# Splitting the key stage's first weights and tokens during the end of the value stage, and taking the token splits off GpSimd

## The chip, the cores and the metric

The program runs on all 8 cores of one Trainium2 chip. Each core has TensorE (PE, matmuls), VectorE (DVE), ScalarE (ACT), GpSimd (POOL), SyncE (SP, which here only issues transfers) and 16 DMA engines; the engines run their own instruction queues in order and meet at semaphores. The metric is device time in microseconds of the slowest core, over several executions; a profile shows one execution, on its slowest core.

## What is computed

One layer of a streaming encoder for two request groups: 2064 prompt tokens (16 of them meta tokens) and, on each core, 16 sample tokens with a cache of 1024. What matters here is the input projection:

```python
def _project(h, g, w_in, kn_g, kn_b):
    z = _rmsnorm(h, g) @ w_in          # rmsnorm: x * rsqrt(mean(x*x) + EPS) * g
    qa, ka, va, qi, ki, wi, qb, kb, vb = jnp.split(z, cuts, axis=-1)
    ki = _layernorm(ki, kn_g, kn_b)
```

Group A's queries `qa` attend to the top 256 keys, chosen by scores of `qi` and `ki`; group B's `qb` attend to all admissible `kb` in two maps. Then follow an output projection and a feed-forward layer. The layer runs once; every product is close to float32.

## The kernel before

**Split products.** A float32 product is made of three reduced ones: each operand is cut into a high part (ScalarE copies it to the format that TensorE reads fast) and a low part (the rest, by subtraction), and TensorE adds high x high, high x low and low x high. A split is thus one ScalarE copy and one subtraction. The norm's factor per feature, `gain`, is multiplied into the weights at their split; the factor per token is applied to the results.

**Stages.** `project_values` makes values, index keys, queries and index scores, `project_keys` the 1024 columns of `kb`, then `attend_sample`, `attend_prompt` and `feed_forward` run. Each stage is a block that ends in a barrier of all engines, after which its semaphores are cleared.

**End of the value stage.** After 17 token tiles come query blocks k = 4 to 9 (`FIRST` to `QBLK - 1`). TensorE runs a block (24 matmuls of 272 columns, L583), then two or three units of index scores (`units_at(k)`, 4 matmuls of 344 columns, L667; two buffers, so a unit waits for the relu two before it). ScalarE's loop for each k: relus of the previous units (L740), the high half of the next query weights (`split`, L710), the high part of the previous query (`query_high`, L731) and one step of a bisection, a halving (`halve_on_scalar`, L185 to L196: one pass over 1040 scores and two tiny updates). VectorE takes a block (L826), adds the relus to the scores (L884, L887), makes the low halves (L812, L831). POOL issues the sends of queries (L533, L538), SP that of the last one (L426), and waits for its landing (L509).

**Key stage.** Tokens come in 5 groups of 416 with 8 chunks of 128 features, weights in 4 blocks of 8 chunks; a step is one block on one group, 24 matmuls of 416 columns (L1142), 20 steps. `late` holds two weight blocks that were loaded in mid-stage, `DTn` two chunks; all else is loaded in the key stage. ScalarE splits token chunks (L1165) and weights in pieces of 128 columns (L1154); VectorE makes the low parts of the first group (L1206) and of all weights (L1200); GpSimd makes the low parts of the other groups (L1115). A chunk of the next group is split ahead: 3, 2, 1 and 2 chunks in the four steps of a group (`next_chunks`); there are 14 slots, so the last two wait until TensorE has used slots in the group's last step. VectorE takes a step's result times the token's factor (`take`, L1219), SP stores it (L1081), ScalarE makes its high parts (L1173), VectorE and GpSimd one of the two low parts each (`key_low`, L1045). Besides, VectorE and ScalarE run halvings over 2064 far scores (L163 to L173 on VectorE, one for each step to step 16, five of them from step 9 on ScalarE) and ScalarE over 1040 near scores. SP loads a step's chunks after the store of two steps before; there are 5 landing places.

## Time and profile before

| | us |
|---|---|
| median of 3 runs | 785.5 (783.2 to 786.57) |
| the profiled execution | 787.29 |
| its span, slowest core (core 3) | 785.5 |
| spans of the 8 cores | 771.1 to 785.5 |
| busy: PE, DVE, ACT, POOL | 720.0, 513.8, 460.7, 125.7 |
| matmuls of the key stage (L1142) | 480, from 213.9 to 322.4 |

The profile is a page (busy time, the span in slices, the costliest groups) and views of the trace: busy time by stretches, the waits of an engine with what ended them, and a timeline of each engine. The granted clock (PEclk) is TensorE's: 1.00 is 2.4 GHz, 0.50 is 1.2 GHz. The table above is to be read with the page's slices: TensorE is busy nine tenths or more nearly everywhere; the clock falls to 0.8 and 0.6 in the eleventh and twelfth of the 40 slices (196 to 236 us), where the key stage begins.

### The profile page before, as it was taken

What the parts mean: (1) busy time and instruction counts of PE and PEld (TensorE: products, weight loads), DVE (VectorE), ACT (ScalarE), POOL (GpSimd) and SP (SyncE); (2) the same over time, 40 slices, a digit from 0 to 9 for tenths busy, and PEclk for the clock granted to TensorE, in tenths of its full rate; (3) what the DMA queues carried; (4) which work ended last, traced back from release to release, by engine and by line L of the source; (5) the groups of instructions that cost most, each with busy time, mean ns of one, the idle gap of its engine ahead of it and who ended that gap; (6) DMA issues with size and microseconds to landing.
All of it is one profiled execution on the core that took longest, in us unless ns stands there. A gap on an engine that the chain in (4) does not pass through costs nothing. (4 is left out here: it accounts for less than half of the span.)

```text
span 785.5 us, 13108 instructions; the slowest of 8 cores (771.1 to 785.5 us)
## 1 busy us (share of the span) xinstructions
PE 720.0 (92%) x4849; PEld 679.7 (87%) x4849; DVE 513.8 (65%) x995; ACT 460.7 (59%) x838; POOL 125.7 (16%) x234
## 2 busy tenths in 40 slices
PE   4899999999689989786899999997899999999995
PEld 4798999999579879544799899997899999999995
DVE  3656888778769976745768733685657666554542
ACT  5634656698665799782446465765546565544440
POOL 1342222123217656200000000000000000000000
PEclk9899999999869999888989999998899999999997
DMA  8994576344376764471921200001845555665511
GB/s 252 301 314 128 181 231 190 100 149 137 88 217 143 186 155 111 125 199 32 278 55 29 54 1 28 3 1 52 275 164 164 178 170 181 172 183 165 184 55 57
DMA packets 47902, 111.63 MB, mean 142 GB/s; under 512 B 10432, under 2 KB 25088, under 8 KB 47200
## 3 DMA queue, kind: packets, MB, share of 16 engines
q1 hardware_dynamic: 45472, 103.03, 45.6%
q0 software_dynamic: 2368, 7.79, 2.7%
q8 instruction: 38, 0.62, 0.3%
q14 instruction: 24, 0.20, 0.1%
HBM read 96.26 MB, written 13.42 MB: 140 GB/s over the span
## 5 line engine op out<-in xcount | busy, mean ns | idle before, releaser
L627 PE MATMUL vacc<-vw_hi,vhi 128*128 128x352 f32 (+1 forms) x272 | 88.5, 325 | 0.0
L627 PE MATMUL vacc<-vw_lo,vhi 128*128 128x352 f32 (+1 forms) x272 | 87.5, 322 | 0.0
L627 PE MATMUL vacc<-vw_hi,vlo 128*128 128x352 f32 (+1 forms) x272 | 87.5, 322 | 0.0
L2152 DVE TENSOR_TENSOR fw_lo<-fw_raw,fw_hi 128x1024 fp32r<-128x1024 f32 x42 | 51.4, 1224 | 36.7 <-ACT fw_hi L2108 36.7
L1142 PE MATMUL kacc<-kx_hi,kw_hi 128*128 128x416 f32 x160 | 60.2, 377 | 15.6 <-DVE kw_lo L1200 10.5
L2036 PE MATMUL facc<-fa_hi,fw_hi 128*128 128x272 f32 x256 | 74.4, 290 | 0.0
L2036 PE MATMUL facc<-fU_hi,fw_hi 128*128 128x272 f32 x256 | 74.2, 290 | 0.0
L2036 PE MATMUL facc<-fa_hi,fw_lo 128*128 128x272 f32 x256 | 74.1, 289 | 0.0
L2036 PE MATMUL facc<-fU_hi,fw_lo 128*128 128x272 f32 x256 | 74.1, 289 | 0.0
L2036 PE MATMUL facc<-fU_lo,fw_hi 128*128 128x272 f32 x256 | 73.7, 288 | 0.0
L2036 PE MATMUL facc<-fa_lo,fw_hi 128*128 128x272 f32 x256 | 73.7, 288 | 0.0
L2108 ACT ACTIVATE fw_hi<-fw_raw 128x1024 fp32r<-128x1024 f32 x42 | 44.1, 1051 | 34.1 <-PE facc L2036 27.3
L1811 ACT ACTIVATE OT<-pTP 128x512 f32<-128x512 f32 (+1 forms) x64 | 33.9, 555 | 50.8 <-PE pTP L1718 50.4
L1733 PE MATMUL pPV<-pV,OT 128*128 128x64 f32 (+2 forms) x464 | 61.5, 276 | 0.3 <-ACT OT L1811 0.3
L1733 PEld LDWEIGHTS pPV<-pV,OT 128*128 128x128 f32 (+1 forms) x464 | 58.6, 195 | 1.7 <-issue 0.8
L1142 PE MATMUL kacc<-kx_lo,kw_hi 128*128 128x416 f32 x160 | 58.6, 366 | 0.0
L1142 PE MATMUL kacc<-kx_hi,kw_lo 128*128 128x416 f32 x160 | 58.4, 365 | 0.0
L1795 ACT ACTIVATE pX<-pX,pmx 128x1040 f32<-128x1040 f32 (+1 forms) x32 | 50.8, 1588 | 6.8 <-DVE pmx L1853 6.8
L2152 DVE TENSOR_TENSOR fw_lo<-S_all,fw_hi 128x1024 fp32r<-128x1024 f32 x29 | 35.4, 1225 | 24.0 <-ACT fw_hi L2108 23.9
L627 PEld LDWEIGHTS vacc<-vw_hi,vhi 128*128 128x128 f32 (+1 forms) x272 | 49.8, 183 | 0.9
L627 PEld LDWEIGHTS vacc<-vw_lo,vhi 128*128 128x128 f32 (+1 forms) x272 | 49.9, 183 | 0.8
L627 PEld LDWEIGHTS vacc<-vw_hi,vlo 128*128 128x128 f32 (+1 forms) x272 | 49.8, 183 | 0.8
(290 smaller groups left out, 1938.9 us busy)
## 6 DMA issues: line engine op xcount, KB each, us to landing
fw_raw<-w_blocks SPq DMA_DIRECT2D x42, 512.0 KB, 3.7
S_all<-w_blocks SPq DMA_DIRECT2D x30, 512.0 KB, 3.6
DTn<-x_groups SPq DMA_DIRECT2D x40, 208.0 KB, 4.1
vraw<-x_tiles SPq DMA_DIRECT2D x16, 512.0 KB, 4.3
vx_row<-x SPq DMA_DIRECT2D x16, 512.0 KB, 5.2
values<-vz POOLq DMA_DIRECT2D x16, 352.0 KB, 3.6
keys<-late SPq DMA_DIRECT2D x20, 208.0 KB, 2.7
pV<-values SPq DMA_DIRECT2D x4, 1024.0 KB, 14.8
```

Of the source, the lines that this page charges most:

```text
L627: mm = pe.matmul(acc[u % 3][0:rows, 0:HALF_Z], xs[i % 2][:, c, 0:rows], ws[:, c, cols], start=(c == 0 and j == 0), stop=(c == DC - 1 and j ...
L1142: mm = pe.matmul(acc[s % 4][:, 0:TG], ws[:, b, c, :], xs[i % XR][:, :], start=(c == 0 and j == 0), stop=(c == DC - 1 and j == 2))
L1733: mm = pe.matmul(pv[:, 0:size], PTr[n % 3][0:rows, j - 4 * k, :], V[0:rows, j, a:a + size], start=(j == 0), stop=(j == nb[t] - 1))
L1795: act.activation(X[g % XB][:, 0:n_of[t]], X[g % XB][:, 0:n_of[t]], ACT.Exp, bias=mx[:, g % 4, k:k + 1], scale=-1.0, accum_out=sm[:, g % 4: ...
L1811: act.activation(PTr[n % 3][0:rows, 0:size, :], TP[bank_use[("p", n)] % 2][0:rows, 0:size, :], ACT.Copy).then_inc(s_pt, 1)
L2036: mm = pe.matmul(acc[u % ACC][:, 0:T], w[s % WR][:, c, :], a, start=first and i == 0, stop=last and i == 2)
L2108: act.activation(w_hi[s % WR][:, :, :], w_raw[s % RAW], ACT.Copy).then_inc(s_whi, 1)
L2152: dve.tensor_tensor(w_lo[s % WR][:, :, :], w_raw[s % RAW], w_hi[s % WR][:, :, :].bitcast(F32), ALU.subtract).then_inc(s_wlo, 1)
```

## The change

The key stage's first work is done at the end of the value stage. `shared_area` lays the key stage's tiles over tiles of the value stage that are no longer used there. After the last value tile SP loads two weight blocks, then chunks 0 to 2, 3 to 5, and the other two weight blocks; chunks 6 and 7 go to `DTn` as chunks 0 and 1 did. Between the query blocks ScalarE and VectorE split weight blocks 0 and 1 (whole, 1024 columns) and chunks 0 to 5. `gain` multiplies the tokens at their split and not the weights. SP issues the sends of all late queries, POOL none of them. The three last score units come ahead of the last query block on TensorE. The landing of the last query is waited for in the key stage. There, VectorE makes all token low parts, ahead of its take, and GpSimd both key low parts of 18 steps and one of a 19th; weight blocks 2 and 3 are split whole.

```diff
+X_READY = 6
+W_READY = 2
...
+        TOKENS_AT = {3: range(0, 2), 4: range(2, 4), 5: range(4, 6)}
...
-            def send_last_queries(k):
+            def send_queries(k):
+                sp.wait_ge(*taken(query_use(k)))
+                sp.dma_start(qS[ORDER[k]], QF[k % QBUF][:, 2 * P:OWN])\
+                    .then_inc(s_tail[k % 2] if k < QBLK - 1 else s_out[1], 16)
                 sp.wait_ge(s_qlo, k + 1)
                 sp.wait_ge(s_qhi, k + 1)
                 for t in range(2):
                     sp.dma_start(qT[k - QI_BLOCKS, t], OUT[k % 2][:, :, t * P:(t + 1) * P].bitcast(F32))\
-                        .then_inc(s_ql, 16)
+                        .then_inc(sent(k)[0], 16)
...
+            sp.wait_ge(s_acc, tile_use(TILES - 1, 1) + 1)
+            for b in range(W_READY):
+                sp.dma_start(kw_raw[:, b], w_keys[:, b]).then_inc(s_kw[b], 16)
+            for c in range(X_READY):
+                if c == X_READY // 2:
+                    send_queries(FIRST)
+                    sp.wait_ge(s_zst[0], 16 * ((TILES + 1) // 2))
+                    sp.wait_ge(s_zst[1], 16 * (TILES // 2))
+                    sp.wait_ge(s_il, last_unit[0] + 1)
+                    sp.wait_ge(s_slo, TILES)
+                sp.dma_start(landed[f"x_raw{c}"][:, :], x_groups[group_place(0), c]).then_inc(s_kx[c], 16)
+            send_queries(FIRST + 1)
+            for b in range(W_READY, KBLK):
+                sp.dma_start(kw_raw[:, b], w_keys[:, b]).then_inc(s_kw[b], 16)
             sp.wait_ge(near.s_pick, 1)
             for c in range(X_EARLY):
-                sp.dma_start(DTn[:, c * TG:(c + 1) * TG], x_groups[group_place(0), c]).then_inc(s_late, 16)
-            send_last_queries(QBLK - 1)
+                sp.dma_start(DTn[:, c * TG:(c + 1) * TG], x_groups[group_place(0), X_READY + c]).then_inc(s_late, 16)
+            for k in range(FIRST + 2, QBLK):
+                send_queries(k)
...
             for k in range(FIRST, QBLK):
+                for u in units_at(k) if k == QBLK - 1 else ():
+                    index_unit(u)
                 query_block(k)
...
-                for u in units_at(k):
+                for u in units_at(k) if k < QBLK - 1 else ():
                     index_unit(u)
...
+            def key_weights_high(b):
+                act.wait_ge(s_kw[b], 16)
+                act.wait_ge(s_acc, tile_use(TILES - 1, 1) + 1)
+                act.activation(kw_hi[:, b], kw_raw[:, b], ACT.Copy).then_inc(s_kwhi, 1)
+
+            def key_tokens_high(c):
+                act.wait_ge(s_kx[c], 16)
+                act.activation(key_tiles[f"x_hi{c}"][:, :], landed[f"x_raw{c}"][:, :], ACT.Copy,
+                               scale=gain_sb[:, c:c + 1]).then_inc(s_kxhi, 1)
...
                     choice.halve_on_scalar(act, near, 2 * (TILES - NEAR_FROM) + k - FIRST - 1)
-            for u in units_at(QBLK - 1)[:2]:
+                if 2 <= k - FIRST < 2 + W_READY:
+                    key_weights_high(k - FIRST - 2)
+                for c in TOKENS_AT.get(k - FIRST, ()):
+                    key_tokens_high(c)
+            for u in units_at(QBLK - 1):
                 relu(u)
             query_high(QBLK - 1)
-            for u in units_at(QBLK - 1)[2:]:
-                relu(u)
...
+                if 2 <= k - FIRST - 1 < 2 + W_READY:
+                    key_weights_low(k - FIRST - 3)
+                for c in TOKENS_AT.get(k - FIRST - 1, ()):
+                    key_tokens_low(c)
+            for u in units_at(QBLK - 1):
+                add_scores(u)
             take_query(QBLK - 1)
             query_low(QBLK - 1)
-            for u in units_at(QBLK - 1):
-                add_scores(u)
+            for c in TOKENS_AT.get(QBLK - 1 - FIRST, ()):
+                key_tokens_low(c)
...
-    POOL_STEPS = STEPS - 1
+    POOL_STEPS = (STEPS - 2, STEPS - 1)
...
-            for s in range(POOL_STEPS + 1):
-                for i in next_chunks(s):
-                    split_x(i)
...
+            for s in range(STEPS):
+                if s == 0:
+                    pool.wait_ge(s_out[0], 32)
+                    pool.wait_ge(s_out[1], 16)
+                for u in range(2):
+                    if s < POOL_STEPS[u]:
+                        key_low(pool, s, u, s_klo[u])
+                        pool.wait_ge(s_klo[u], s + 1)
...
-                    if b == 0:
-                        pe.wait_ge(s_xlo, i + 1)
-                    if g == 0:
-                        pe.wait_ge(s_wlo, s * DC + c + 1)
+                    if b == 0 and i >= X_READY:
+                        pe.wait_ge(s_xlo, splits_before(i + 1))
+                    if g == 0 and b >= W_READY:
+                        pe.wait_ge(s_wlo, b - W_READY + 1)
...
+            for i in range(X_READY, DC):
+                split_x(i)
+            for b in range(W_READY, KBLK):
+                split_w(b)
             for s in range(STEPS):
+                for i in next_chunks(s):
+                    split_x(i)
                 take(s)
```

The new VectorE functions mirror ScalarE's: `key_weights_low` subtracts a block's high half, `key_tokens_low` makes `x_raw * gain - x_hi` in one operation, and so does `split_x` of the key stage.

## Rows read from the trace of the kernel before

**Rows 1.** Busy us by stretch: PE, PEld, DVE, ACT, POOL (instructions), clock, DMA, GB/s.
```profile
core 3: us, PE busy (x) PEld busy (x) DVE busy (x) ACT busy (x) POOL busy (x), PEclk, DMA share, GB/s
178.00:188.00 10.00, 9.11 (x71) 8.85 (x70) 7.96 (x12) 6.61 (x14) 3.06 (x5) 1.00 0.62 194
188.00:207.10 19.10, 18.26 (x131) 17.41 (x130) 16.66 (x23) 17.87 (x35) 8.70 (x14) 1.00 0.17 51
207.10:213.95 6.85, 0.00 (x1) 0.03 (x1) 4.07 (x7) 2.32 (x6) 0.62 (x2) 0.67 0.27 77
213.95:229.50 15.55, 11.90 (x31) 9.60 (x32) 9.72 (x30) 9.64 (x29) 0.00 (x0) 0.50 0.90 257
229.50:284.00 54.50, 52.16 (x274) 50.66 (x272) 51.51 (x70) 37.96 (x78) 34.85 (x31) 1.00 0.66 164
284.00:292.00 8.00, 5.23 (x18) 4.41 (x19) 4.26 (x6) 7.80 (x15) 5.33 (x6) 0.79 0.53 136
292.00:322.40 30.40, 30.35 (x161) 29.61 (x159) 19.15 (x28) 27.79 (x53) 16.57 (x15) 1.00 0.42 107
```

**Rows 2.** What TensorE waited for, 170 to 335 us: total us, times, longest.
```profile
PE kacc L1142 <- DVE kw_lo L1200: 10.5, 3, 6.8
PE kacc L1142 <- POOL kx_lo L1115: 5.1, 5, 1.7
```

**Rows 3.** VectorE's timeline, two takes: start, us, operation, out<-in, shapes, count.
```profile
304.21 0.59 DVE L1219 TENSOR_TENSOR late<-kacc,late 128x416 f32<-128x416 f32 x1 [0.15 <-PE kacc L1142]
...
308.76 0.59 DVE L1219 TENSOR_TENSOR late<-kacc,late 128x416 f32<-128x416 f32 x1 [3.11 <-PE kacc L1142]
```

**Rows 4.** ScalarE's timeline: start, us, operation, out<-in, shapes, count, idle time before.
```profile
188.03 1.06 ACT L710 ACTIVATE vhi<-vx_row 128x1024 fp32r<-128x1024 f32 x1
...
189.46 1.15 ACT L185 ACTIVATE vjunk<-S_all,choice_v 128x1040 int8<-128x1040 f32 x1
...
191.35 1.36 ACT L740 ACTIVATE vR<-vLG 128x688 f32<-128x688 f32 x2
...
205.41 1.38 ACT L740 ACTIVATE vR<-vLG 128x688 f32<-128x688 f32 x2
...
212.37 0.55 ACT L1165 ACTIVATE kx_hi<-DTn 128x416 fp32r<-128x416 f32 x1 [3.11 <-PEq L79]
...
270.91 0.55 ACT L1165 ACTIVATE kx_hi<-DTn 128x416 fp32r<-128x416 f32 x1 [1.49 <-DMA DTn<-x_groups]
...
284.47 0.99 ACT L1165 ACTIVATE kx_hi<-DTn 128x416 fp32r<-128x416 f32 x2
```

**Rows 5.** Busy time and clock of one microsecond after TensorE stopped; columns as before.
```profile
209.00:210.00 1.00, 0.00 (x0) 0.00 (x0) 0.97 (x2) 0.26 (x1) 0.00 (x0) 0.71 0.74 220
```

**Rows 6.** TensorE's timeline: a query block's first matmul, its score units, a restart.
```profile
197.28 0.29 PE L583 MATMUL vacc<-vxq_hi,vhi 128*128 128x272 f32 x1
...
200.30 1.42 PE L667 MATMUL vLG<-vKI,vQI 128*128 128x344 f32 x8
...
223.97 0.69 PE L1142 MATMUL kacc<-kx_hi,kw_hi 128*128 128x416 f32 x1 [2.52 <-DVE kw_lo L1200]
```

**Rows 7.** VectorE's timeline: the value stage's last operation, then the key stage.
```profile
207.50 2.74 DVE L887 SCALAR_TENSOR_TENSOR S_all<-vR,vW,S_all 128x688 f32<-128x688 f32 x3
...
213.72 0.59 DVE L1206 TENSOR_TENSOR kx_lo<-DTn,kx_hi 128x416 fp32r<-128x416 f32 x1
...
246.12 2.36 DVE L163 TENSOR_SCALAR_CACHE_REDUCE kjunk<-S_all,choice_v 128x2064 int8<-128x2064 f32 x1
...
248.93 0.59 DVE L1219 TENSOR_TENSOR late<-kacc,late 128x416 f32<-128x416 f32 x1
249.55 1.39 DVE L1045 TENSOR_TENSOR K<-late,K 64x416 fp32r<-64x416 f32 x1
...
263.34 0.58 DVE L1219 TENSOR_TENSOR late<-kacc,late 128x416 f32<-128x416 f32 x1
...
290.50 0.58 DVE L1045 TENSOR_TENSOR K<-late,K 64x416 fp32r<-64x416 f32 x1
```

**Rows 8.** GpSimd's timeline beside VectorE's 249.55 row.
```profile
249.41 1.08 POOL L1115 TENSOR_TENSOR kx_lo<-DTn,kx_hi 128x416 fp32r<-128x416 f32 x1 [1.60 <-issue]
```

More of the change, by code:

```diff
@@ L73, in key_group, with overlay, shared_area @@
     return slice(a, a + TG)
+def overlay(ctx, nc, tiles):
+    return {name: ctx.enter_context(nc.sbuf_tensor(name, shape, dt, side="right")) for name, shape, dt in reversed(tiles)}
+def shared_area(ctx, nc):
+    wide = [("w_hi", [P, DC, ZCOLS], F32R), ("w_lo", [P, DC, ZCOLS], F32R), ("z0", [P, ZCOLS], F32), ("z1", [P, ZCOLS], F32),
+            ("KIS", [P, SKEYS], F32R), ("stack", [P, 2, 2, DH], F32)] + [(f"x_row{i}", [P, D_MODEL], F32) for i in range(3)]
+    key_tiles = [("kw_hi", [P, KBLK, DC, P], F32R), ("kw_lo", [P, KBLK, DC, P], F32R)]
+    key_tiles += [(f"x_{part}{i}", [P, TG], F32R) for i in range(SLOTS_IN_AREA) for part in ("hi", "lo")]
+    key_tiles += [("far_junk8", [P, 2112], I8)]
+    landing = [("kw_raw", [P, KBLK, DC, P], F32)]
+    for i in range(X_READY):
+        landing += [(f"beside{i}", [P, TG], F32), (f"x_raw{i}", [P, TG], F32)]
+    landing += [("above", [P, 2 * TG * (SLOTS_IN_AREA - X_READY) + 2112 // 4], F32)]
+    with ExitStack() as passing:
+        at_values = overlay(passing, nc, wide)
+    with ExitStack() as passing:
+        landed = overlay(passing, nc, landing)
+    return at_values, landed, overlay(ctx, nc, key_tiles)
 def free_semaphores(nc, sems):
```

188 lines of the change are left out of this document (89 added, 99 removed).

## The prediction, made before the changed kernel ran

> **What bounds the kernel now.** I read the busy time by stretch first, then what TensorE waits for, then the timelines of single engines. TensorE is 92% busy over the span, so a stage is worth looking at only where it stands or runs at half clock. That is around the change from the value stage to the key stage. From 188 to 207.1 TensorE is busy for 18.3 of 19.1 us and ScalarE for 17.9; the stage's tail is full on both. It then stands for 6.85 us, and from 213.95 to 229.5 does only 31 matmuls at a granted 0.50 (1.2 of 2.4 GHz) with the DMA engines 90% busy: tokens and weights are loaded and split while TensorE waits for them [rows 1]. The waits say the same: 10.5 us for the low parts of the key weights, 6.8 us of it the first wait, and 5.1 us in five pieces for low parts of tokens that GpSimd makes [rows 2].
>
> How much is there to win? VectorE takes two step results 4.55 us apart (304.21, 308.76) where TensorE sets the pace [rows 3]; a step has 24 matmuls, so one costs 0.19 us at full clock. The 31 before 229.5 are worth 5.9 us: the stage runs as if it had begun at 229.5 - 5.9 = 223.6 at full speed. The other 449 (480 less 31) would take 85.1 us and take 92.9 (to 322.4). So 7.8 us are lost after the start: 2.5 in 229.5 to 284, 4.6 in 284 to 292, nothing worth naming in 292 to 322.4 (counts times 0.19, [rows 1]).
>
> **The change, part by part.** My sum keeps one order: when the value stage ends, when TensorE is up to speed, what it loses on the way, what follows it.
>
> *ScalarE's work in the tail.* Added are two high halves of weights of 128x1024, the form of a query split (1.06 us), and six high halves of tokens, a pair at 0.99: 2.1 + 3.0 = 5.1 us [rows 4]. The tail's loop on ScalarE is two or three relus (a pair 1.36), a split, a query's high part and a halving, which takes from 189.46 to 191.35 [rows 4]. With TensorE 96% busy beside it there are two bounds. If the 5.1 us fill gaps, TensorE ends as now; if they don't, every relu after them comes 5.1 us later, and TensorE, which may run only two score units ahead of the relus, stops. ScalarE's gaps lie ahead of the added work: 3.4 us from 178 to 188, 1.2 in the 19.1 us after [rows 1]. So I take the second. My paper schedule puts the relu now at 205.41 [rows 4] at 210.8 (5.1, and 0.3 for a relu and a query's high part that meet a late producer); bounds 208.5 and 212.5.
>
> *The new order at the tail's end.* The last query block now comes after the last three score units. The third of these waits for that relu (0.68 us, to 211.5). TensorE has then stood since about 207.7, 3.8 us. It stopped at 207.1 in the kernel before and its clock fell between 209 and 210 (mean 0.71 there) [rows 5]. After short stops a mean of 0.79 over 284 to 292 is 3.4 us at half clock; it stayed at 0.50 all through 213.95 to 229.5, the last 5.5 us of it (from 223.97) without a stop [rows 1, 6]. So the unit (0.7 us at full clock, half the 1.42 us row) and some 11 of the block's 24 matmuls (197.28 to 200.30 at full clock, 3.0 us [rows 6]) run at half clock: the block ends at about 217.3. Take, high and low part of 272 columns are under 0.6 each by the 416-column rows, 1.5 in all; two token low parts of 0.59 follow on VectorE [rows 7]: 220. SP's sends of the last query lie beside them, and nobody waits any longer for their landing here. From VectorE's last end (207.50 + 2.74) to the first instruction of the key stage (212.37) were 2.1 us [rows 4, 7]; I keep them: the key stage begins at 222.0 instead of 212.4. The tail grows by 9.6 us; bounds 4 (gaps absorb, clock stays up) and 11.
>
> *VectorE and the queues in the tail.* VectorE adds two weight low parts and six of tokens; by column count from the 0.59 row [rows 7], 1.45 and 0.59 each, 6.4 us at most. Four of the six token parts and both weights lie in time that VectorE would wait for ScalarE's later relus; the last two I have counted. They cost their full 6.4 us if ScalarE is less late than I think. Twenty-odd DMAs move: POOL's sends of queries 4 to 8 go to SP, behind loads of weights and tokens. What is queued behind SP's new waits are only later loads, needed in the key stage; TensorE waits for none of them, and a query's output buffer is wanted two blocks later. Nothing, with 0 to 1 us as bounds. The 1 MB load of key weights in mid-stage moves to a time when the DMA engines are 17% busy [rows 1]: nothing.
>
> *The key stage's start.* No wait of 6.8 us, no broken start. TensorE has two weight blocks and six chunks; chunks 6 and 7 are split while it works at 18 matmuls of half clock. It loses only half of its time at low clock: 3.4 us by the case of 284 to 292, 5.5 as the most, so 1.7 to 2.7; I take 2.2. It is then as if begun at 224.2, against 223.6: the start alone is worth minus 0.6 us. All of the stall's disappearance is paid for in the tail.
>
> *The key stage's course.* GpSimd had 12 operations per group of four steps (eight token low parts, four key low parts); it now has eight key low parts. VectorE swaps four key low parts for eight token low parts. Its step is a halving, 246.12 to 248.93 (2.81), a take (0.59) and two token parts (1.18 at most): 4.58 against TensorE's 4.55 [rows 3, 7]. That is a tie until step 8; later half of the halvings are ScalarE's, as now. The factor as a per-partition multiplier I price at nothing, from below and above by 0.1 us per token part (same columns, same passes). Against VectorE stands that two more passes of 2.36 us [rows 7] lie in steps 0 and 1, so that it is about 3 us behind TensorE at step 2. It may be 4 behind: TensorE wants chunk 6 of a new group 18 matmuls (3.4 us) into it, and VectorE splits it just before its take. The excess stalls TensorE. What is added by GpSimd: a key low part took 0.58 us while GpSimd was idle (290.50) and 1.39 (249.55) beside a GpSimd operation that began at 249.41 and took 1.08 [rows 7, 8]. Started 0.14 us after that, it would end at 249.41 + 1.08 + 0.58 = 251.07 if it waited it out; it ended at 250.94. I take 0.35 us of this per step, as the halving's last update meets GpSimd's second operation, 2 us by step 8. So stalls of 2.5 us in all instead of 7.8; bounds 0 and 7. What was late in 284 to 292, chunks queued behind key parts on GpSimd, is gone: VectorE makes a pair in 1.2 us.
>
> The Trainium skill (SBUF — State Buffer, Who interferes with whom) has a rule that speaks against this part: a VectorE instruction with two SBUF inputs and a GpSimd instruction that reads SBUF exclude each other, and the later one blocks until the earlier is done. By that rule the trace agrees, with the 1.39 us against 0.58. By it, the eight moved operations meet the lock as the four key low parts did; the sum would then be 785, the second rival below.
>
> *The end.* After TensorE's last matmul VectorE has three key low parts instead of four: minus 0.6 us [rows 7].
>
> **Sum.** 224.2 + 480 x 0.19 (91.2) + 2.5 = 317.9 against 322.4: minus 4.5; with the end, minus 5.1. All later stages move along. Span 785.5 becomes 780.4, the profiled execution's 787.29 becomes 782.2. The median shown, 785.5, is 1.8 us under that execution, so I forecast **780.5 us**; with the bounds of its own terms (stalls 1 to 4, tail +8 to +11) 777 to 784.
>
> **Rivals.**
> - *The tail hides the work.* ScalarE's additions meet gaps, and TensorE never stops as long as after 207.1, so that its clock holds: 2.1 us less at the last block, 2.5 fewer stalls as the shorter tail leaves VectorE less behind. For it: TensorE itself is at 96% there, some of it could wait. Against: ScalarE's rows are back to back. 780.5 - 4.6 = 776, down to 773.
> - *The lock makes VectorE the pace.* If all twelve two-input operations of a group (eight token parts, four updates) meet GpSimd at 0.35 us each, a group costs VectorE 4 x 4.58 + 4.2 = 22.5 against 18.2; over the six steps from 2 to 8 that is 6.4 us on top of 3, so 5.4 over the allowed 4, and two stops long enough to lower the clock (1.6): stalls of 7 instead of 2.5. 785: no change. For it 1.39 against 0.58; against it, GpSimd has a third fewer operations.
> - *Slower: a loop through VectorE's order.* VectorE now splits a step's chunks before its take, and SP loads chunks only after the take two steps back. A take at 263.34 was followed by its third chunk's high half at 270.91 [rows 4, 7]: 7.6 us; with that half (0.55), the low part (0.59) and the take (0.59) 9.3 less overlap of 0.6, under two steps of TensorE (9.1). If ScalarE's two halvings (about 4.7 us) stand ahead of that high half in most steps, it is 10.5: 1.4 us for each of 9 pairs, 12.6, less the 2.5 already counted: 780.5 + 10.1 = 790.5. It makes the kernel slower than now from about 9.9 us per two steps (7.5 spread over 9 pairs). Against it: TensorE may be four steps ahead of a take.
> - *The change doesn't do what it says*: blocks ready but TensorE kept by something else at the start (a barrier longer than 2.1 us). It would show as idle time beyond 2.1; I give it no share of its own, as nothing there waits for a transfer.
>
> **How the numbers follow.** Forecast 0.45, hidden tail 0.25, lock 0.17, loop 0.13. Range 773 to 788: it leaves out most of the loop and the ends of the others. A measurement tells about 0.5% from no change, 3.9 us: under 781.6 is faster, over 789.4 slower. The forecast's own spread lies 65% under 781.6 (0.29), the hidden tail all of it (0.25), the lock a sixth (0.03): 0.57. Slower: most of the loop, 0.11. The rest, 0.32, is no change.
>
> **What would show it.** A first key matmul 8 to 11 us later than now, with no wait behind it but a clock of 0.50 for 3.4 to 5.5 us; two stops of TensorE of 3 us or more in the tail, both for a relu; no wait for GpSimd's token parts; VectorE's takes trailing TensorE by 3 to 5 us at steps 2 to 8; TensorE's last key matmul at about 318. The forecast is wrong if the tail grows by less than 6 us, or if stalls of the key stage exceed 5 us.

## The result, and the profile after

The changed kernel took 791.05 us (median of 8 runs) against 785.86 for the kernel before beside it; the ratio is **1.0061 [1.0042, 1.008]**: slower by 0.6%, where 780.5 and faster was forecast. The profiled execution took 788.57 us (span 786.6, core 0).

For this case and the experiments I cut the path of each core at three places of the trace: from ScalarE's last scaling of value results to the end of the value stage's last matmul (**tail**), on to the first key matmul (**gap**), on to the first matmul of the next stage (**key stage**). The table has means over the cores of one execution whose mean granted clock was 0.95 or more; where there was none it has all eight (marked *). Ratios leave out executions in which one die (cores 0 to 3, 4 to 7) was over 1% slower than the other or the time over 1.5% above the kernel's fastest; where too few were left there is none.

| kernel | cores | tail | gap | key stage | sum | ratio to before |
|---|---|---|---|---|---|---|
| before | 7 | 28.6 | 6.9 | 111.1 | 146.6 | |
| changed | 8 | 39.7 | 4.5 | 107.0 | 151.3 | 1.0061 [1.0042, 1.008] |
| take_first | 6 | 39.1 | 4.5 | 105.2 | 148.9 | 1.0039 [0.9984, 1.0094] |
| chunks_first | 6 | 39.3 | 4.5 | 104.7 | 148.6 | 1.0046 [0.9959, 1.0132] |
| units_last | 2 | 34.7 | 5.6 | 107.3 | 147.6 | |
| raw_only | 6 | 33.8 | 7.7 | 105.8 | 147.3 | |
| raw_units_last | 8* | 30.5 | 7.3 | 107.7 | 145.4 | 1.0035 [1.0016, 1.0055] |
| raw_units_last_take_chunks | 2 | 29.6 | 7.4 | 103.9 | 140.8 | 1.0031 [1.0013, 1.0048] |
| units_last_take_chunks | 8* | 34.3 | 5.6 | 107.2 | 147.1 | 1.0059 [1.0038, 1.0079] |
| gpsimd_parts | 8 | 39.4 | 4.5 | 100.0 | 143.9 | 0.9984 [0.9956, 1.0012] |
| no_factor | 8 | 39.5 | 4.5 | 105.1 | 149.2 | 1.0029 [0.9999, 1.0059] |
| blank_parts | 8 | 39.4 | 4.5 | 102.6 | 146.6 | 0.998 [0.9956, 1.0004] |
| blank_no_factor | 8 | 39.4 | 4.5 | 101.0 | 144.9 | |
| blank_no_factor_take | 8 | 39.2 | 4.5 | 100.0 | 143.7 | 0.9931 [0.9882, 0.9981] |
| scaled_weights | 6 | 41.5 | 4.5 | 100.5 | 146.5 | 1.0021 [0.9976, 1.0067] |
| scaled_units_last | 2 | 37.6 | 5.0 | 101.4 | 144.0 | 1.0124 [1.0083, 1.0166] |
| raw_scaled | 8 | 31.7 | 7.3 | 101.7 | 140.7 | 0.993 [0.9903, 0.9957] |

Cores of one execution differ: the changed kernel's key stage takes 103.7 to 110.1 us, which leaves some 0.7 us (a standard error) on a mean of eight. The experiments also ran on four chips. Differences of 1 to 2 us between rows are hardly beyond that.

The sum grew by 4.7 us, about the whole of the measured 5.2. Tail and gap grew by 8.7, the key stage shrank by 4.1. On these places the forecast comes to: first key matmul at 222.0 (core 3, before 213.95: +8.05); next stage's first matmul 5.1 earlier, at 321.8 instead of 326.9; so a key stage of 99.8 instead of 112.9.

The busy time by stretch of the changed kernel, core 0, answers to [rows 1]:
```profile
core 0: us, PE busy (x) PEld busy (x) DVE busy (x) ACT busy (x) POOL busy (x), PEclk, DMA share, GB/s
188.00:200.50 12.50, 8.98 (x67) 8.70 (x65) 10.18 (x13) 12.37 (x23) 0.99 (x2) 1.00 0.85 165
200.50:217.10 16.60, 12.22 (x60) 11.64 (x61) 13.99 (x18) 12.10 (x22) 0.00 (x0) 0.71 0.33 99
217.10:223.67 6.57, 2.05 (x15) 1.86 (x13) 2.07 (x4) 0.46 (x2) 0.04 (x1) 0.76 0.15 41
223.67:251.50 27.83, 24.07 (x114) 22.98 (x114) 20.54 (x27) 12.94 (x22) 8.88 (x7) 0.92 0.52 146
251.50:258.00 6.50, 6.19 (x24) 5.98 (x25) 6.43 (x10) 4.73 (x10) 2.29 (x2) 0.74 0.83 190
258.00:293.00 35.00, 32.21 (x169) 31.11 (x168) 31.69 (x44) 25.85 (x49) 15.44 (x15) 1.00 0.64 162
293.00:299.00 6.00, 5.71 (x15) 4.96 (x16) 3.10 (x5) 5.87 (x12) 1.17 (x1) 0.50 0.56 143
299.00:330.00 31.00, 30.82 (x160) 29.82 (x158) 19.37 (x30) 28.08 (x52) 15.72 (x14) 0.99 0.40 109
```
And what TensorE waited for (170 to 335 us), beside [rows 2]:
```profile
PE vLG L717 <- ACT vR L804: 7.9, 3, 4.0
PE kacc L1215 <- DVE x_lo L1276: 6.2, 3, 3.2
PE kacc L1215 <- PEq L106: 4.5, 1, 4.5
...
PE kacc L1215 <- DVE kx_lo L1276: 1.1, 2, 0.9
```
ScalarE is busy 12.37 of 12.5 us where the splits are, and TensorE now waits 7.9 us for relus. The broken start is gone (the 4.5 is the barrier), but 7.3 us of waits for token low parts have come, now from VectorE (6.5 in the mean of the cores, 3.6 to 7.7), and each of the two long ones is followed by a stretch at low clock: 24 matmuls in 251.5 to 258, 15 in 293 to 299, where full speed does 34 and 32. The tail's two stops, and the last block at half clock, in TensorE's timeline:
```profile
200.55 1.31 PE L717 MATMUL vLG<-vKI,vQI 128*128 128x344 f32 x4 [3.57 <-ACT vR L804]
...
213.11 1.52 PE L717 MATMUL vLG<-vKI,vQI 128*128 128x344 f32 x4 [4.04 <-ACT vR L804]
214.42 0.43 PE L633 MATMUL vacc<-vxq_hi,vhi 128*128 128x272 f32 x1
```

How VectorE came to be late, in its timeline on core 0 (start, us, operation):
```profile
232.07 1.21 DVE L1276 SCALAR_TENSOR_TENSOR x_lo<-DTn,gain,x_hi 128x416 fp32r<-128x416 f32 x2 [3.91 <-ACT x_hi L1237]
...
239.05 1.22 DVE L1276 SCALAR_TENSOR_TENSOR kx_lo<-DTn,gain,kx_hi 128x416 fp32r<-128x416 f32 x2 [2.12 <-ACT kx_hi L1237]
240.18 0.58 DVE L1289 TENSOR_TENSOR late<-kacc,late 128x416 f32<-128x416 f32 x1
240.68 2.74 DVE L178 SCALAR_TENSOR_TENSOR S_all<-DTf,S_all 128x2064 f32<-128x2064 f32 x1
...
247.67 0.58 DVE L1289 TENSOR_TENSOR late<-kacc,late 128x416 f32<-128x416 f32 x1
...
250.76 0.43 DVE L200 SCALAR_TENSOR_TENSOR choice_v<-choice_v,choice_widths 128x1 f32<-128x1 f32 x1
251.11 1.20 DVE L1276 SCALAR_TENSOR_TENSOR x_lo<-DTn,gain,x_hi 128x416 fp32r<-128x416 f32 x2
```
in ScalarE's, for the same chunks:
```profile
231.39 1.18 ACT L1237 ACTIVATE x_hi<-DTn,gain 128x416 fp32r<-128x416 f32 x2 [4.68 <-DMA DTn<-x_groups]
...
238.37 1.18 ACT L1237 ACTIVATE kx_hi<-DTn,gain 128x416 fp32r<-128x416 f32 x2 [5.27 <-DMA DTn<-x_groups]
```
and in SyncE's, which issues the loads (`DTf` is the 1 MB of far distances, `DTn` the chunks):
```profile
225.43 0.43 SPq L1154 DMA_DIRECT2D DTf<-dist_late  x1
225.90 0.54 SPq L1148 DMA_DIRECT2D late<-rinv  x1
226.49 2.19 SPq L1143 DMA_DIRECT2D DTn<-x_groups  x2
```
In steps 0 and 1 VectorE stands 3.91 and 2.12 us for chunks that have not landed, with the takes queued behind. The take of step 2 comes at 247.67; chunks 14 and 15, at 251.11, end TensorE's wait of 3.2 us. Seven of the eight cores stop there, for 1.8 to 3.2 us.

The second long stop has another cause, in ScalarE's, VectorE's and TensorE's timelines:
```profile
283.43 2.02 ACT L212 ACTIVATE far_junk<-S_all,choice_v 128x2064 int8<-128x2064 f32 x1 [0.70 <-DVE choice_v L200]
...
286.19 1.11 ACT L212 ACTIVATE knear_junk<-S_all,choice_v 128x1040 f32<-128x1040 f32 x1
...
288.08 0.63 ACT L1237 ACTIVATE x_hi<-DTn,gain 128x416 fp32r<-128x416 f32 x1
```
```profile
288.74 0.65 DVE L1276 SCALAR_TENSOR_TENSOR x_lo<-DTn,gain,x_hi 128x416 fp32r<-128x416 f32 x1 [2.89 <-ACT x_hi L1237]
...
292.60 2.03 DVE L1276 SCALAR_TENSOR_TENSOR x_lo<-DTn,gain,x_hi 128x416 fp32r<-128x416 f32 x2
```
```profile
293.29 0.71 PE L1215 MATMUL kacc<-x_hi,kw_hi 128*128 128x416 f32 x1 [2.58 <-DVE x_lo L1276]
```
A far and a near halving stand on ScalarE ahead of a chunk's high half. VectorE waits 2.89 us for that half, with a take and a halving of its own queued behind, so its next two chunks are late. All eight cores stop in step 12 so, for 1.6 to 2.6 us, after VectorE stood 2.9 to 3.7 us. What this order costs by itself no run here shows.

What an operation takes is in the groups by line (232 to 325 us; count, busy us, mean ns):
```profile
L1276 DVE SCALAR_TENSOR_TENSOR x_lo<-DTn,gain,x_hi 128x416 fp32r<-128x416 f32 x22 | 17.6, 836 | 14.7 <-ACT x_hi L1237 14.7
L1276 DVE SCALAR_TENSOR_TENSOR kx_lo<-DTn,gain,kx_hi 128x416 fp32r<-128x416 f32 x10 | 7.8, 809 | 2.1 <-ACT kx_hi L1237 2.1
L200 DVE SCALAR_TENSOR_TENSOR choice_v<-choice_v,choice_widths 128x1 f32<-128x1 f32 x11 | 5.2, 473 | 0.4
L1237 ACT ACTIVATE x_hi<-DTn,gain 128x416 fp32r<-128x416 f32 x22 | 13.3, 635 | 12.9 <-DMA DTn<-x_groups 12.9
L1132 POOL TENSOR_TENSOR K<-late,K 64x416 fp32r<-64x416 f32 x34 | 40.8, 1201 | 59.3 <-ACT K L1246 57.8
```
A token low part takes 0.83 us on VectorE (0.59 forecast), a halving's update 0.47 (0.22 in the forecast's 2.81), a high part 0.635 on ScalarE (0.55 in [rows 4]).

### The profile page after: what moved, and what is told of

Its sections match the earlier page's. It is cut to its first block and busy times, and to the rows that moved or that the text cites. A ratio compares the mean times of both kernels' runs of the same rounds, so it can differ in the third digit from the quotient of the medians.

```text
span 786.6 us, 13033 instructions; the slowest of 8 cores (775.2 to 786.6 us)
## 1 busy us (share of the span) xinstructions
PE 715.7 (91%) x4849; PEld 676.8 (86%) x4849; DVE 514.9 (65%) x981; ACT 458.2 (58%) x810; POOL 100.5 (13%) x204
## 5 line engine op out<-in xcount | busy, mean ns | idle before, releaser
L677 PE MATMUL vacc<-w_hi,vhi 128*128 128x352 f32 (+1 forms) x272 | 88.7, 326 | 1.4 <-DVE z L920 1.4
L677 PE MATMUL vacc<-w_hi,vlo 128*128 128x352 f32 (+1 forms) x272 | 87.7, 322 | 0.0
L677 PE MATMUL vacc<-w_lo,vhi 128*128 128x352 f32 (+1 forms) x272 | 87.7, 322 | 0.0
L1883 ACT ACTIVATE OT<-pTP 128x512 f32<-128x512 f32 (+1 forms) x64 | 33.8, 554 | 49.1 <-PE pTP L1790 48.8
L1215 PE MATMUL kacc<-x_hi,kw_hi 128*128 128x416 f32 x120 | 44.9, 375 | 10.8 <-DVE x_lo L1276 6.2
L1132 POOL TENSOR_TENSOR K<-late,K 64x416 fp32r<-64x416 f32 x37 | 44.1, 1191 | 63.0 <-ACT K L1246 61.3
L677 PEld LDWEIGHTS vacc<-w_hi,vhi 128*128 128x128 f32 (+1 forms) x272 | 49.8, 183 | 2.7 <-DVE z L920 1.7
L677 PEld LDWEIGHTS vacc<-w_lo,vhi 128*128 128x128 f32 (+1 forms) x272 | 49.8, 183 | 0.8
L677 PEld LDWEIGHTS vacc<-w_hi,vlo 128*128 128x128 f32 (+1 forms) x272 | 49.8, 183 | 0.8
L2108 PEld LDWEIGHTS facc<-fa_lo,fw_hi 128*128 128x128 f32 x256 | 48.3, 189 | 0.0
```

The lines of the kernel that those rows point to most:

```text
L677: mm = pe.matmul(acc[u % 3][0:rows, 0:HALF_Z], xs[i % 2][:, c, 0:rows], ws[:, c, cols], start=(c == 0 and j == 0), stop=(c == DC - 1 and j ...
L1132: engine.tensor_tensor(K[other, 2 * b + u, key_group(g)], KF[s % 3][part, :], K[part, 2 * b + u, key_group(g)].bitcast(F32), ALU.subtract) ...
L1215: mm = pe.matmul(acc[s % 4][:, 0:TG], ws[:, b, c, :], xs[i % XR][:, :], start=(c == 0 and j == 0), stop=(c == DC - 1 and j == 2))
L1883: act.activation(PTr[n % 3][0:rows, 0:size, :], TP[bank_use[("p", n)] % 2][0:rows, 0:size, :], ACT.Copy).then_inc(s_pt, 1)
L2108: mm = pe.matmul(acc[u % ACC][:, 0:T], w[s % WR][:, c, :], a, start=first and i == 0, stop=last and i == 2)
```

## The experiments

Theory O: late chunks, in VectorE's order, cost the key stage. T: the tail alone costs. L: VectorE is simply full. Lines are those of the changed kernel unless said.

**take_first and chunks_first.** The first takes a step's result ahead of the splits; the second issues two loads earlier.
```diff
             for s in range(STEPS):
+                take(s)
                 for i in next_chunks(s):
                     split_x(i)
-                take(s)
```
```diff
+            for i in next_chunks(1):
+                load_x(i)
             sp.dma_start(DTf[:, :], dist_late).then_inc(s_dt, 16)
...
-                for i in next_chunks(s + 1):
+                for i in next_chunks(s + 1) if s > 0 else ():
```


> VectorE takes a step's result first and splits the next group's chunks behind it; all else as in the changed kernel (791.05 us, 1.0061 of the kernel before). Theory O (VectorE's order with late chunks): in the changed kernel VectorE stood 3.91 and 2.12 us ahead of the takes of steps 0 and 1 for chunks that had not landed, and was 5.8 us behind TensorE at step 2; here the takes do not wait for chunks, the split of chunks 14 and 15 comes no later than TensorE wants it, and the waits of TensorE for token low parts in the key stage (6.2 us in 3 in the changed kernel) fall below 3 us; the next stage starts 3 to 5 us earlier, 786.5 to 788, ratio to the kernel before 1.001 to 1.003. Theory T (the tail alone): the key stage is not what costs; waits only move, 790 to 792, 1.005 to 1.008. Theory L (VectorE is full, whatever its order): chunks now come later by a take and a halving, stalls grow, 792 to 796.

> SyncE issues the loads of chunks 11 and 12 ahead of the 1 MB load of far distances and of the second broadcast of reciprocals; all else as in the changed kernel. Theory O (late chunks at the start): ScalarE's wait of 5.27 us for chunk 11 ends 4 to 5 us earlier, the take of step 1 at about 236 instead of 240.2, VectorE's lag at step 2 about 2 to 3 us instead of 5.8, and the stall of 3.16 us at 251.8 is under 1: 787 to 789, ratio 1.002 to 1.004. Theory T (the tail alone): 790 to 792. Theory L (VectorE is full): the lag is made by its own work, the stall moves by less than 1 us: 790 to 792 too, but with the wait for the DMA gone.

Both shorten the key stage, by 1.8 and 2.3 us, and the tail, which they do not touch, not by more than 0.6. In sum that is 2.4 and 2.7: under the 3 to 5 that O gave for the first, within its 2 to 4 for the second. The ratios are too wide to decide; TensorE's waits inside the key stage say more. In the mean of the table's cores they are 6.5 us in the changed kernel (2.5 before step 8, 4.0 from there on), 6.1 in take_first (2.9 and 3.1) and 5.5 in chunks_first (0.7 and 4.8), here on core 0 of chunks_first:
```profile
PE kacc L1217 <- DVE x_lo L1278: 3.4, 3, 1.9
PE kacc L1217 <- DVE kx_lo L1278: 0.6, 1, 0.6
```
So earlier loads take most of the early stop away, as O has it. The order does not: with the take first, VectorE comes to chunks 14 and 15 later, as L said, and TensorE still stops for them, for 2.1 to 3.0 us; what take_first saves lies from step 8 on. The late chunks are real, but not the whole cause.

**units_last and raw_only.** The old order of block and units, on ScalarE and VectorE too; no splits in the tail.
```diff
-                for u in units_at(k) if k == QBLK - 1 else ():
-                    index_unit(u)
                 query_block(k)
...
-                for u in units_at(k) if k < QBLK - 1 else ():
+                for u in units_at(k):
...
```
```diff
-                if 2 <= k - FIRST < 2 + W_READY:
-                    key_weights_high(k - FIRST - 2)
-                for c in TOKENS_AT.get(k - FIRST, ()):
-                    key_tokens_high(c)
...
+            split_w(0)
+            for i in range(DC):
+                split_x(i)
+            for b in range(1, KBLK):
+                split_w(b)
...
```


> The tail's end in the order of the kernel before: the last query block ahead of the last three score units; added splits, loads and the key stage as in the changed kernel. Theory T (the tail pays: the last query block runs after a stop, at a low clock, and only because it stands behind a late relu): TensorE fills its wait for the relu with the block, the first key matmul comes 2 to 4 us earlier than 224.0 (mean of the cores), 787 to 789, ratio 1.002 to 1.004. Theory S (the added splits alone set the tail's end, whatever stands last): 223.5 to 225, 790 to 792. If the tail gets shorter but the end of the kernel doesn't move, the key stage's start is bound by the late chunks (theory O): first key matmul early, next stage's first matmul still at 331.

> The loads of weights and chunks stay in the tail, but none of its splits: ScalarE and VectorE split a weight block, then eight chunks, then the other blocks at the start of the key stage; order of the last query block as changed. My account: without 5.1 us of splits on ScalarE TensorE's two waits for relus in the tail (3.57 and 4.04 us) vanish, and the key stage starts 6 to 8 us earlier than 224.0, at 216 to 218; there TensorE waits about 2 us for the first split and then follows ScalarE's 0.55 us and VectorE's 0.6 us a chunk against 0.57 of its own (three matmuls of 0.19) at full clock, so 2 to 4 us are given back. The next stage starts 3 to 5 us earlier: 786 to 788, ratio 1.000 to 1.003. Rival O (late chunks and VectorE's lag bind the key stage, whenever it begins): with more splits at its start VectorE is later still, the whole gain of the tail is given back as waits for token low parts, 790 to 793.

The order is worth 3.9 us of tail and gap: the tail is 34.1 to 34.7 on all eight cores of that run, against 39.1 to 40.4. The splits are worth 5.9 us of tail (3.5 us of waits for relus are left on core 0, as the block still stands last), of which 3.2 come back as the wait for the first split, more than the 2 I expected. So raw_only's first key matmul comes 2.7 us earlier and not 6 to 8; the next stage starts 4.0 earlier, within the 3 to 5, as the key stage shrank by 1.2. Theory T holds for the tail, but not for the missing 7 us of the key stage.

**raw_units_last, and the earlier edits on top.** Both tail edits in one, then take_first and chunks_first added, then those added to units_last.

> Loads in the tail, no splits there (as in the run raw_only), and the last query block again ahead of the last three score units. Counted from ScalarE's last scaling of values to the next stage's first matmul, mean of the undisturbed cores: before 146.6 us (tail 28.6, gap 6.9, key stage 111.1), changed 151.3 (39.7, 4.5, 107.0), raw_only 147.3 (33.8, 7.7, 105.8). Theory T (splits ahead of relus and the new order lengthen the tail, each by itself): the tail is the old 28.6 to 30, the gap 8 to 9 (raw_only's 3.2 of first splits on top of 5.6), the key stage 105 to 107: 142 to 146, that is 1 to 4.5 us under before; ratio 0.995 to 1.000. Rival D (3.4 MB of loads and the sends moved to SyncE's queue hold up the tail): the tail stays at 32 or more though neither the splits nor the order are there, with waits for a DMA: 146 to 149, ratio 1.000 to 1.004.

> As raw_units_last, and VectorE takes a step's result before it splits the next group's chunks, and SyncE issues the loads of chunks 11 and 12 ahead of the 1 MB load of far distances. Theory O (late chunks in VectorE's order cost the key stage; 2.4 us by take_first, 2.7 by chunks_first, counted to the next stage's first matmul): both mend the same lag, so 2 to 4 us less than raw_units_last: 139 to 143 against before's 146.6; 779 to 783 us, ratio 0.991 to 0.997. Rival L (VectorE is full with eight token low parts a group): nothing beyond raw_units_last, 142 to 146.

> The splits stay in the tail as changed; the last query block ahead of the last score units; takes before splits; chunks 11 and 12 loaded first. If the three effects add (order 3.9 in tail and gap, the key stage 2 to 4): 151.3 less 6 to 8, 143.5 to 145.5 against before's 146.6; 781 to 785 us, ratio 0.995 to 1.000. If VectorE is full (rival L), the earlier key stage only finds VectorE later: 146 to 148, ratio 1.000 to 1.003.

The tail is 30.5 and 29.6 us: with both tail edits nearly all of the growth is gone. The 1 to 2 us left I put down to loads and sends, which no run takes away alone (rival D's 32 is not reached in the mean). The sums of the first two runs lie where they were expected, the ratios, forecast at 1.000 or less, do not. The third run, whose tail is that of units_last, missed both; its 147.0 is where rival L has it. But in it and in the first all eight cores were granted 0.81 in the key stage (rows under the last heading), so that neither key stage compares with the others. A ratio goes by the slowest core, and in every execution of the three at least two cores had a mean clock near 0.93 or less; I take that for the reason why the ratios stayed above 1. The two cores of the second run that kept the clock have a key stage of 103.9, 3.1 under the changed kernel's.

**gpsimd_parts.** Who makes the parts, undone; the factor of the chunks from the seventh on is left out with it, and no split stands ahead of VectorE's takes any more.
```diff
-    POOL_STEPS = (STEPS - 2, STEPS - 1)
+    POOL_STEPS = (0, STEPS - 1)
...
+                for i in next_chunks(s):
+                    split_x(pool, i)
+                if 0 < s <= POOL_STEPS[1]:
...
+                    key_low(pool, s - 1, 1, s_klo[1])
```


> GpSimd makes the token low parts of the later groups and one key low part of each step, VectorE the other, as in the kernel before; tail and preparation as changed. It leaves out the norm's factor of the token chunks from the seventh on. This is the swap of work between GpSimd and VectorE undone alone. Theory O (late chunks in VectorE's order cost the key stage): VectorE no longer stands for chunks, its takes of steps 0 and 1 come at 231 to 236, but GpSimd's part returns the pieces of before (5.1 us in five): key stage 104 to 106 instead of 107.0. Rival G (GpSimd's twelve operations a group are what stalls TensorE, as my prediction had it): key stage 107 to 111, total 151 to 155, ratio 1.006 to 1.011.

The key stage takes 100.0 us, 7.0 less, below both theories. TensorE's waits on core 0:
```profile
PE kacc L1224 <- POOL kx_lo L1192: 0.7, 2, 0.4
PE kacc L1224 <- POOL x_lo L1192: 0.4, 1, 0.4
```
GpSimd's chain, which I had blamed for before's pieces, stalls TensorE for 1.1 us in all (1.3 in the mean). The change's swap, with the factor and the order that go with it, is itself the loss. The next two runs ask by which part.

**no_factor and blank_parts.** The factor left out; GpSimd writes without reading.
```diff
-                act.activation(x_hi[i % XR][:, :], x_raw[raw_slot(i)], ACT.Copy,
-                               scale=gain_sb[:, i % DC:i % DC + 1]).then_inc(s_xhi, 1)
+                act.activation(x_hi[i % XR][:, :], x_raw[raw_slot(i)], ACT.Copy).then_inc(s_xhi, 1)
...
```
```diff
-                        key_low(pool, s, u, s_klo[u])
+                        key_blank(s, u)
...
+                pool.memset(K[(1 - u) * DH:(2 - u) * DH, 2 * b + u, key_group(g)].bitcast(F32), 0.0).then_inc(s_klo[u], 1)
```


> As the changed kernel, but from the seventh token chunk on ScalarE and VectorE split without the norm's factor (left out); VectorE still makes the low parts, GpSimd the key low parts. The run gpsimd_parts, which changed both, brought the key stage from 107.0 to 100.0 us. Theory P (who makes the parts): the factor is worth its 0.09 us per high part on ScalarE (0.634 against 0.545) and nothing on VectorE, key stage 105.5 to 107. Theory F (the factor, as a per-partition multiplier, is what costs): key stage 100 to 103, VectorE's token low parts at about 0.6 us instead of 0.87.

> As the changed kernel, but in place of its key low parts (left out in all steps but the last) GpSimd writes zeros of the same shape, so that it reads nothing from SBUF. Theory K (GpSimd's reads beside VectorE's two-input operations lengthen these): VectorE's token low parts fall from 0.87 to 0.58 to 0.65 us, its halvings' updates from 0.47 to 0.4, and the key stage from 107.0 to 101 to 104. Theory Q (the order on VectorE and the late chunks, whatever an operation takes): the parts may be short, but VectorE still stands for the chunks of steps 0 and 1 and is late at step 2: key stage 104.5 to 107.

Groups by line of blank_parts, core 0, same stretch:
```profile
L1282 DVE SCALAR_TENSOR_TENSOR x_lo<-DTn,gain,x_hi 128x416 fp32r<-128x416 f32 x22 | 13.4, 647 | 16.9 <-ACT x_hi L1243 16.9
...
L200 DVE SCALAR_TENSOR_TENSOR choice_v<-choice_v,choice_widths 128x1 f32<-128x1 f32 x12 | 2.6, 219 | 0.4
...
L1195 POOL MEMSET K<- 64x416 f32 x37 | 16.3, 440 | 82.2 <-ACT K L1252 79.8
```
and of no_factor:
```profile
L1275 DVE TENSOR_TENSOR x_lo<-DTn,x_hi 128x416 fp32r<-128x416 f32 x22 | 14.7, 705 | 14.4 <-ACT x_hi L1237 14.4
...
L1237 ACT ACTIVATE x_hi<-DTn 128x416 fp32r<-128x416 f32 x22 | 11.6, 545 | 11.9 <-DMA DTn<-x_groups 11.8
```
With GpSimd busy but reading nothing, the low part falls from 836 to 647 ns and the update from 473 to 219, and the key stage by 4.4 us: theory K. GpSimd is also busy for less time here (16.3 us against 40.8), but within one kernel the two cases stand side by side: over the eight cores of the changed kernel, from 8 us into the stage on, 96 low parts that met no GpSimd operation took 643 ns in the mean and 147 that met one 851; 77 that met a write of blank_parts took 648. What stays in blank_parts are 4.2 us of waits, 3.0 of them from step 8 on. no_factor's 105.1 lies between its two theories. The factor is worth 1.9: some 0.06 us on VectorE (647 against 0.59) and 0.09 on ScalarE a chunk (635 against 545). The Trainium skill (ScalarE: Activation LUTs, What ACT_TABLE_LOAD costs) gives some 93 ns for each per-partition pointer operand; the trace agrees, with 90. The Trainium skill (SBUF — State Buffer, Who interferes with whom) says that a VectorE instruction with two SBUF inputs contends with a GpSimd instruction that reads SBUF, not with one that only writes it. The trace agrees with that rule on both halves, with 851 and 648 ns.

A long operation alone does not stop TensorE. In gpsimd_parts a halving's update takes 690 ns on core 0, longer than in the changed kernel, but only VectorE's takes stand behind it, and TensorE may be four steps ahead of a take.

**Do the shares add up?** blank_no_factor joins the two, blank_no_factor_take adds the order of take_first.

> blank_parts and no_factor together: GpSimd writes zeros in place of its key low parts, and from the seventh chunk on tokens are split without the factor (both left out); VectorE still splits ahead of its take. Alone they brought the key stage from 107.0 to 102.6 and 105.1 us. Theory one lag (each edit only shortens the same lag of VectorE, which is worth no more than 7 us): 100 to 101.5. Theory sum: 107.0 - 4.4 - 1.9 = 100.7 and, with the order still to come, less than 99 in the next run.

> As blank_no_factor (the same parts left out), and VectorE takes a step's result before it splits. Theory one lag: no more than gpsimd_parts gave, 99.5 to 100.5, with TensorE's waits for token low parts under 1 us; what is left over 91.2 us of full speed is the start at low clock, the stage's end and its barrier. Theory sum: 98 to 99.

The key stage takes 101.0 and 100.0 us: 6.0 of the 6.3 that the two gave singly, then 1.0 of the 1.8 for the order. That is the theory "one lag", worth 7 us, reached from either side: the parts back with GpSimd (100.0), or VectorE without contention, factor and order (100.0). That the two are equal to 0.1 is chance. TensorE's waits are 2.9 us in blank_no_factor_take, not under the 1 that I expected, against 1.3 in gpsimd_parts; from the last key matmul to the next stage the first takes 3.9 and the second 5.2.

**Versions that compute everything.** The factor goes back into the weights, by GpSimd in the tail, and the token parts to GpSimd as in gpsimd_parts: scaled_weights with the tail as changed, scaled_units_last, and raw_scaled on top of raw_units_last.
```diff
+            def scale_weights(b):
+                pool.wait_ge(s_kw[b], 16)
+                pool.wait_ge(s_acc, tile_use(TILES - 1, 1) + 1)
+                pool.tensor_tensor(kw_raw[:, b], kw_raw[:, b],
+                                   gain_sb[:, :].rearrange("p (c o) -> p c o", o=1).to_broadcast([P, DC, P]),
+                                   ALU.mult).then_inc(s_kwg, 1)
...
```


> GpSimd multiplies the key weights by the norm's factors where they have landed, in the value stage's tail, where it is idle; tokens are split without a factor, and from the ninth chunk on GpSimd makes their low parts and one key low part a step (as before the change); order of the tail as changed. If the run gpsimd_parts shows what the swap is worth and GpSimd's four multiplications of 128x1024 meet VectorE's score updates for less than 2 us: tail 39 to 41, gap 4.5, key stage 99.5 to 101, 143.5 to 146 against 146.6 before and 151.3 changed; ratio 0.996 to 1.000. Rival: the multiplications (2 to 3 us each at GpSimd's pace for 416 columns) block VectorE in the tail or come after ScalarE wants the block: tail 42 to 45, total 147 to 150, ratio 1.001 to 1.005.

> As scaled_weights, with the last query block again ahead of the last three score units. Effects add: tail and gap 40.3 instead of 44, key stage 100: 140 to 142 against before's 146.6, ratio 0.990 to 0.996. Rival: where the last query block stands ahead of the units all cores were granted 0.81 of the clock from 222 to 388 us in the runs units_last_take_chunks and raw_units_last; if that returns, the key stage is 103 to 106 and the stages behind it lose 3 to 5 more: ratio 1.000 to 1.004.

> Everything is computed. No splits in the tail, the last query block ahead of the last score units (as raw_units_last), GpSimd multiplies the key weights by the norm's factors in the tail and makes the later token low parts and one key low part a step. If the shares add up: tail 29.5 plus 2 for GpSimd's multiplications (41.5 against 39.5 in scaled_weights), gap 7.4, key stage 100 to 102, so 139 to 141 from ScalarE's last scaling of values to the next stage, against 146.6 before and 151.3 changed; cores at the clock of before 770 to 773 us in the mean against 778, ratio 0.991 to 0.995. Rival: all cores granted 0.81 through the key stage, as in the other runs with this order: 144 to 147, ratio 0.998 to 1.004.

The key stage is 100.5 to 101.7 us in all three, as gpsimd_parts said; GpSimd's multiplications lengthen the tail by 1.8 (41.5), 2.9 and 1.2. scaled_weights missed its sum (143.5 to 146) by 0.5 and its ratio (0.996 to 1.000), scaled_units_last its sum (140 to 142) by 2.0 and its ratio (0.990 to 0.996). Six cores of scaled_units_last had a mean clock of only 0.925 to 0.93, four of them with a key stage of 107 to 108 us; its ratio of 1.0124 goes with those and not with the 144.0 of the other two. raw_scaled gave 782.3 us (median) and **0.993 [0.9903, 0.9957]**, faster than both kernels and as expected; its sum of 140.7 is 5.9 under before. TensorE's waits on its core 0:
```profile
PE kacc L1233 <- DVE x_lo L1201: 7.3, 1, 7.3
...
PE kacc L1233 <- POOL x_lo L1201: 1.0, 2, 0.6
PE kacc L1233 <- POOL kx_lo L1201: 0.7, 2, 0.4
```
The 7.3 is the barrier and the first splits together. With this order of the tail, splits made ahead shorten the gap from 7.3 or 7.4 to 5.6 (units_last) and lengthen the tail from about 30 to 34.7: 1.8 us bought for 4 to 5.

## Why the prediction was wrong

**The failed step** is the key stage's course: "stalls of 2.5 us in all instead of 7.8". The changed kernel has 6.5 us of waits there and some 3.7 us of low clock behind them in the mean of its cores, 10.2 in all, where the prediction called itself wrong from 5 on. The 2.5 did not come out of my own terms either: 3 us behind plus 2 is 1 over the allowed 4, and the rest has no term. One by one:
- *"4.58 against TensorE's 4.55 ... a tie".* VectorE's step is a halving of 3.05 (2.35 + 0.08 + 0.15 + 0.47), a take of 0.58 and two parts of 0.83: 5.3 us. Of the 0.7 too many, 0.25 is the update and 0.38 the parts beside GpSimd's reads (836 less 647, twice), 0.1 the factor. Over six steps that is 4 us of lag, where the next term had 2.
- *"I take 0.35 us of this per step".* It was 0.63. I had let one operation a step meet GpSimd; over the eight cores 86 of 96 updates and 147 of 243 low parts met one. This is the mechanism of the rival "the lock makes VectorE the pace", at some 0.2 us an operation instead of its 0.35; taken away alone it gave back 4.4 us. I gave it 0.17, with its price from one row (1.39 against 0.58 [rows 7]) and my own from how operations would happen to fall.
- *"I price at nothing"* the factor: 1.9 us in the key stage. VectorE's 0.06 lies inside my 0.1; ScalarE's 0.09 a high part had no term.
- *"about 3 us behind TensorE at step 2".* On core 0 the take of step 2 was 8.1 behind (247.67, the step's last matmul ended at 239.53); over the cores it was 3.6 to 8.1. In the kernel before takes came as late (that of step 3 at 248.93 [rows 7], 6.8 behind on core 3), but no split of a later chunk stood behind them. And I had looked at two extra passes, not at the loads: chunks 11 and 12 stand on SP's queue behind 1 MB and a broadcast, and VectorE's new order puts the takes behind them. Earlier loads gave back 2.3 us.
- *"What was late in 284 to 292, chunks queued behind key parts on GpSimd, is gone".* It came back as the stop in step 12. I had read the kernel before wrongly in part: ahead of its first stop there (1.4 us, at 284.7) GpSimd was idle for 3.08 us, and the chunk's high half stood behind ScalarE's two halvings. ScalarE's and GpSimd's timelines on core 3 of the kernel before:
```profile
278.24 2.02 ACT L185 ACTIVATE kjunk<-S_all,choice_v 128x2064 int8<-128x2064 f32 x1
...
281.00 1.11 ACT L185 ACTIVATE knear_junk<-S_all,choice_v 128x1040 f32<-128x1040 f32 x1
...
282.90 0.54 ACT L1165 ACTIVATE kx_hi<-DTn 128x416 fp32r<-128x416 f32 x1
```
```profile
283.56 1.07 POOL L1115 TENSOR_TENSOR kx_lo<-DTn,kx_hi 128x416 fp32r<-128x416 f32 x1 [3.08 <-issue]
```
  Halvings ahead of a high half belong to the rival "a loop through VectorE's order", to which I gave steps of later groups. They cost one long stop, in step 12, and not 1.4 us for each of nine pairs, so that the rival's 790.5 beside the measured 791.05 is chance.
- On core 0 stops of 3.2 and 2.6 us cost nearly their length again in clock: 10 and 17 matmuls of 0.19 fewer in the two stretches after them, 5 us with the 0.6 us of stop that lies in these. With 7.3 us of waits that is beyond the bounds of 0 to 7.

**What held.** The tail: +8.7 to the first key matmul for +8.05 (to the stage's first instruction, 1.6 us ahead of that matmul before and none now, +10.3 for +9.6), by the mechanism given: two stops of 3.57 and 4.04 us for relus, and matmuls of the last block at 0.43 instead of 0.29 [rows 6]. The end: 4.1 us from the last key matmul to the next stage against 4.7, so -0.6 as said. The start cost 2.1 us of low clock for 2.2. For POOL's sends on SP's queue I had 0 to 1 us; if all that is left of the tail's growth is theirs and the loads', it was 1 to 2.

**The sum.** Forecast -5.1, measured +4.7: 9.8 us apart. The tail has 0.7 of it, the key stage 9.0: it takes 107.0 where I had 99.8 (7.2), and core 3, from whose rows I worked, took 112.9 before against a mean of 111.1 (1.8 that the other cores had not to gain). "Slower" had 0.11, all of it on the loop; the case that came is the lock, the factor, late chunks and ScalarE's halvings together. I had priced the rivals one at a time, though three that lengthen the step of the same engine do not exclude each other.

## What to carry to other kernels

Before work is moved to an engine whose step already equals the pace, sum its step with the durations that its operations have beside their new neighbours: a two-input operation was 0.64 us alone and 0.85 beside a reading GpSimd. Ask whose output the pacing engine waits for: a longer delay cost TensorE next to nothing where only takes stood behind it. Look at what an in-order engine will queue behind the moved work (here takes behind loads), and price rivals that load the same engine together, not as alternatives. Preparing the next stage under the end of this one pays only where the engines of the tail have room; ScalarE, 17.9 of 19.1 us busy, had none.

## What the hardware showed that I had not expected

In the profiled execution of raw_units_last all eight cores ran the key stage at a granted 0.81, between the two levels of 0.50 and 1.00, while in raw_scaled, with the same order in the tail, none did. Busy time of 230 to 320 us, core 0, first of raw_units_last:
```profile
230.00:320.00 90.00, 89.88 (x421) 89.12 (x419) 72.10 (x101) 70.21 (x129) 41.82 (x36) 0.81 0.50 135
```
then of raw_scaled:
```profile
230.00:320.00 90.00, 83.53 (x429) 79.98 (x428) 72.37 (x105) 70.91 (x135) 55.77 (x51) 0.99 0.53 142
```
At 0.81 TensorE is busy all the time: VectorE's lag vanishes behind the slower pace. In one execution of raw_units_last_take_chunks the six cores at 0.81 took 106.7 to 107.8 us for the key stage and the other two 103.2 and 104.6. So a kernel whose work was shorter need not be faster.

The low clock falls on pairs of cores. In units_last cores 0 to 3, 6 and 7 were granted 0.81 from 230 to 320 us, cores 4 and 5 0.96 and 0.98; in take_first cores 2 and 3 alone 0.81 and 0.82. The Trainium skill (TensorE: Matmul & The Clock Gate, Seeing it yourself) tells of a current limit that takes a whole die to 13/16 of the clock. The trace agrees in the figure, 0.81, but not in the die: cores 4 to 7 are one die, and in units_last only two of them were slowed. With the same work on all eight cores raw_scaled was granted 0.99 and the kernel before 0.98 on its core 0 in the same stretch. raw_scaled ran on another chip than raw_units_last, so whether the chip or the kernel kept it from the low clock was not settled here.
